# Five edits to a long one-core layer kernel: first norm and projections, narrow attention units, the start of the down projections, the second merge, NSA strips

## What was changed

Five places are edited at once. (1) The first 16 units of w_ada leave the ring and go through two side buffers in twelve groups; x is loaded first, in halves; the sum of squares is run on VectorE with two closing matmuls; h is made tile by tile, and the first four glu units are accumulated together, tile by tile, as h comes. Conv sums move from after qkv units 6 and 7 to after units 8 and 9. (2) In both attentions two narrow parts are joined into one unit: in the first the parts of 128 and 256 keys, in the second the two branches for query tiles 0 and 1; 16 units become 12, and 64 become 48. (3) The down projection takes its first unit's banks in another order. (4) The barrier after the second attention goes; the high and low parts of the RWKV branch are made in the last turns of the attention. (5) In the NSA stage small matmuls go two (or four) together between the big ones, with a second bank for the spreads.

```diff
+            sp.dma_start(X[:, 0:4, :], x_tiles[:, 0:4, :]).then_inc(s_x, 16)
+            sp.dma_start(X[:, 4:8, :], x_tiles[:, 4:8, :]).then_inc(s_mem, 16)
             sp.dma_start(CB, c_rows[:, :]).then_inc(s_c, 16)
+            sp.dma_start(CON[:], const[:, :]).then_inc(s_prm, 16)
             sp.dma_start(PRM[:], cols[:, :]).then_inc(s_prm, 16)
+            for j in range(2):
+                load_modulation(sp, 0, j)
             for j in range(W_SLOTS):
-                sp.dma_start(W[:, j, :], stream[j]).then_inc(w_full[j], 16)
+                sp.dma_start(W[:, j, :], stream[j + SHIFT["glu"]]).then_inc(w_full[j], 16)
+            for j in range(2, 4):
+                load_modulation(sp, 0, j)
+            for g in range(1, 4):
+                if g >= 2:
+                    sp.wait_ge(s_late, 4 * (g - 1))
+                for j in range(4):
+                    load_modulation(sp, g, j)
+            late_loads(sp, 0)
...
         def dve_front(dve):
-            for n in range(12):
-                modulate(n)
...
             for k in range(DT):
+                for j in (2 * k, 2 * k + 1):
+                    modulation(dve, j // 4, j % 4)
+                dve.wait_ge(s_late, 2 * k + 2)
+                V.tensor_tensor(MOD[...], MOD[...], b_ada ..., ALU.add).then_inc(s_dve, 1)
+                dve.wait_ge(s_dve, k + 1)
+                V.scalar_tensor_tensor(GM[:, 8 + k:9 + k], ...).then_inc(s_ev, 1)
+                if k == 0:
+                    dve.wait_ge(g_root, FIRST_NORM + 1)
+                    V.reciprocal(ST[:, 0, :], ST[:, 1, :]).then_inc(g_rec, 1)
+                    dve.wait_ge(g_rec, FIRST_NORM + 1)
                 V.tensor_tensor(H[:, k, :], X[:, k, :], ST[:, 0, :], ALU.mult).then_inc(f_hat, 1)
-                if k % 2:
-                    modulate(12 + k // 2)
...
+            late_modulation(dve, 1)
             dve.wait_ge(l_sum, 1)
...
-            late_modulation(dve, 1)
+            late_modulation(dve, 2)
...
         def pe_front(pe):
             for k in range(DT):
+                pe.wait_ge(f_h, k + 1)
+                for u in range(W_SLOTS):
+                    last = nc.tensor.matmul(psum[u][:, :], W[:, u, k * P:(k + 1) * P], h_tiles[k], start=(k == 0),
+                                            stop=(k == DT - 1))
...
+        def modulation(dve, g, j):
+            w, full, n = group(g)
+            at = group_unit(g, j)
+            dve.wait_ge(full[j], n)
+            nc.vector.scalar_tensor_tensor(w[:, j, :], w[:, j, :], 1.0, CB, ALU.mult, ALU.mult, accum_out=MOD[:, at:at + 1])\
+                .then_inc(s_late, 1)
...
+            units1 += [unit_of(pair, parts[0:2], True, False), unit_of(pair, parts[2:3], False, False),
+                       unit_of(pair, parts[3:4], False, True)]
...
+                if qi < 2:
+                    units2.append(unit_of(pair, parts, qi == 0, False))
+                else:
+                    units2 += [unit_of(pair, parts[0:1], False, False), unit_of(pair, parts[1:2], False, qi == 3)]
...
         def act_pairs(act, stage, units, out, first=None, tail=None):
+                        for m, part in sums_of(units, i, c):
+                            p = PB[stage][i % 4][c][:, part["at"]]
+                            last = nc.scalar.activation(p, p, ACT.Exp, scale=-1.0, bias=SM[:, m:m + 1],
+                                                        accum_out=SM[:, 16 + m:17 + m])
+                if tail is not None and n < i < n + TURN:
+                    tail(act, i - n - 1)
...
+        def act_y_high(act, i):
+            act_hi(act, YRP[0][4 * i:4 * i + 4], [YR[:, k, :] for k in range(4 * i, 4 * i + 4)])
+        def dve_y_low(dve, i):
+            if i < 4:
+                for k in (2 * i, 2 * i + 1):
+                    dve.wait_ge(s_act, BASE["mix2"].act + k + 1)
+                    nc.vector.tensor_tensor(YRP[1][k], YR[:, k, :], YRP[0][k], ALU.subtract).then_inc(s_dve, 1)
...
         def pe_down(pe, stage, up):
-            for j in range(2):
-                pe.wait_ge(s_ev, e0 + 2 * (j + 1))
-                part(j, 0, j, range(4, DT), start=(j == 0))
+            pe.wait_ge(s_ev, e0 + 2 * (FT - 1))
+            part(0, 0, 0, (4, 5, 6, 7, 0, 1), start=True)
+            part(1, 0, 1, (4,))
+            pe.wait_ge(s_prod, BASE[up].prod + FT)
+            part(0, 0, 0, (2, 3), start=True).then_inc(unit_done, 1)
+            part(1, 0, 1, (5, 6, 7, 0, 1, 2, 3)).then_inc(unit_done, 1)
             pe.wait_ge(s_ev, e0 + 2 * FT)
-            for j in range(2):
-                part(j, 0, j, range(4), start=(j == 0)).then_inc(unit_done, 1)
...
-            dve_pairs(dve, "attend2", units2, dve_out2)
-            stage_end(dve, "attend2")
+            dve_pairs(dve, "attend2", units2, dve_out2, dve_y_low)
...
-        MEAN_AT, VAR_AT, OUT_AT = 2, 6, 15
+        MEAN_AT, VAR_AT, OUT_AT = 1, (7, 9, 11, 13), 15
-        SPREAD_AT = {s: n for n, s in enumerate((23, 24, 25, 26, 29, 30, 31, 32, 36, 37, 38, 39))}
+        SPREAD_AT = {s: 2 * n for n, s in enumerate((24, 26, 29, 31, 36, 38))}
+        SPREAD_BANK = 5, 6
```

More of the change, by code:

```diff
@@ L71 @@
 for _name, _n in STREAM:
-    if _name != "cakv":
-        RING.append((_name, ADA_FIRST if _name == "ada" else _n))
+    if _name not in ("ada", "cakv"):
+        RING.append((_name, _n))
     for _after, _part in (("mixo1", "kv1"), ("down1", "kv2"), ("caq", "kv3")):
@@ L89 @@
     N_RING += _n
-assert N_RING % W_SLOTS == 0 and N_RING + ADA_LATE == N_UNITS
+assert N_RING % W_SLOTS == 0 and N_RING + ADA_FIRST + ADA_LATE == N_UNITS
 NSA_UNITS = 20
@@ L633, in pe_pairs @@
                             pe.wait_ge((b_act, b_dve)[i], 2)
-                        nc.tensor.matmul(psum[2 * (i % 2) + c][:, 0:u["nk"]], u["q"][c], u["k"][c], start=True,
-                                         stop=True).then_inc(p_sc, 1)
+                        for part in u["parts"]:
+                            last = nc.tensor.matmul(psum[2 * (i % 2) + c][:, part["at"]], part["q"][c], part["k"][c],
+                                                    start=True, stop=True)
+                        last.then_inc(p_sc, 1)
                 if i == 1 and first is not None:
@@ L647, in pe_pairs @@
                             pe.wait_ge(p_pt[c], a0 + j)
-                        for b in range(units[j]["nk"] // P):
+                        for b in range(units[j]["width"] // P):
                             last = nc.tensor.transpose(psum[4 + c][:, b * P:(b + 1) * P],
@@ L651, in pe_pairs @@
                         last.then_inc(p_tr, 1)
-                if blocks is not None and 8 <= i < 12:
-                    pe_block_turn(pe, i - 8)
+                if blocks is not None and 6 <= i < 10:
+                    pe_block_turn(pe, i - 6)
                 if i >= SUM:
@@ L680, in pe_pairs, with sums_of, act_pairs @@
                         pe.wait_ge(copied, a0 + j + 1)
[L681 to L687, removed]
+                    for part in u["parts"]:
+                        n_b, b0 = part["nk"] // P, part["at"].start // P
+                        closes = blocks is None or u["last"] and u["pair"] > 0 and part is u["parts"][-1]
+                        for b in range(n_b):
+                            for c in range(2):
+                                last = nc.tensor.matmul(bank[DH * c:DH * (c + 1), part["cols"]], part["v"][c][b],
+                                                        PT[stage][j % 2][c][:, (b0 + b) * P:(b0 + b + 1) * P],
+                                                        start=(blocks is None and b == 0), stop=(b == n_b - 1 and closes))
                     last.then_inc(p_pv, 1)
-        def act_pairs(act, stage, units, out, first=None):
+        def sums_of(units, i, c):
+            parts = units[i]["parts"]
+            return [(4 * (i % 4) + len(parts) * c + k, part) for k, part in enumerate(parts)]
+        def act_pairs(act, stage, units, out, first=None, tail=None):
             a0, n = BASE[stage].pair, len(units)
             for i in range(n + SUM + 2):
-                if first is None and 9 <= i < 13:
-                    act_block_copy(act, i - 9)
+                if first is None and 7 <= i < 11:
+                    act_block_copy(act, i - 7)
                 if TURN <= i < n + TURN:
                     j = i - TURN
-                    w = units[j]["nk"]
+                    w = units[j]["width"]
                     act.wait_ge(p_tr, 2 * (a0 + j) + 1)
@@ L726, in scores @@
                     dve.wait_ge(p_tr, 2 * (a0 + i - 4) + c + 1)
-                nc.vector.tensor_tensor_reduce(PB[stage][i % 4][c][:, 0:w], psum[2 * (i % 2) + c][:, 0:w], u["bias"][c],
-                                               -1.0, 3.0e38, ALU.add, ALU.min, SM[:, m:m + 1]).then_inc(p_max, 1)
+                for m, part in sums_of(units, i, c):
+                    last = nc.vector.tensor_tensor_reduce(PB[stage][i % 4][c][:, part["at"]],
```

(68 more changed lines are left out.)

196 lines of the change are left out of this document (92 added, 104 removed).

## The computation

```python
def first_block(x, c, ...):
    mod = silu(c) @ w_ada + b_ada                  # 6 x 1024 values, from 48 units of weights
    sh_m, sc_m, gt_m, sh_f, sc_f, gt_f = split(mod, 6)
    h = rms_norm(x, g_pre_mix) * (1 + sc_m) + sh_m # first norm and modulation
    z = h @ w_in + b_in                            # q, k, v, glu_a, glu_b, gates
    a = chunked_rel_attention(q, k, v, rel_bias) @ w_attn_o     # 8 heads
    u = causal_dwconv(glu_a * sigmoid(glu_b), w_dw, b_dw)       # 31 taps
    cb = silu(layer_norm(u)) @ w_conv_o + b_conv_o
    y = (sigmoid(gate_a) * a + sigmoid(gate_b) * cb) @ w_mix_o
    x = x + gt_m * rms_norm(y, g_post_mix)
    ...                                            # conv_ffn: up, 3 taps, gelu product, down
def second_block(x, mem, ...):
    # RWKV-7 mixer; NSA attention: selected and window branches, 16 heads, 64 wide
    s_s = q . k_sel * scale + bias ; p_s = softmax(s_s) ; o_s = p_s . v_sel
    s_w = q . k_win * scale + bias ; p_w = softmax(s_w) ; o_w = p_w . v_win
    out = gate[0] * o_c + gate[1] * o_s + gate[2] * o_w
    # merge of both branches, cross attention, conv_ffn_2 (up, taps, silu product, down)
```

## The kernel as it stood

| what | value |
|---|---|
| median of 3 runs (2433.46 to 2437.2) | 2436.0 us |
| profiled execution, its own time | 2437.35 us |
| its span in the profile | 2435.6 us |
| PE busy | 2303.1 us (95%) |
| DVE, ACT, POOL busy | 1120.2, 691.9, 1228.7 us |
| first projection's idle time before it, for ACT's H (L834) | 15.7 us |
| first small PE product's idle time before it, for a DMA | 20.1 us |
| chain that ended last | PE 74%, POOL 10%, issue 8%, DVE 5% |

### Profiler output for the unedited kernel

The page is one execution under the profiler, slowest core; times in us unless marked ns, Lnnn a source line. Parts: engine busy times, 40 slices in busy tenths (PEclk is TensorE's granted clock), DMA queues, the critical chain, the costliest instruction groups (busy, mean ns, idle before and its releaser), DMA issues.

```text
span 2435.6 us, 39710 instructions
## 1 busy us (share of the span) xinstructions
PE 2303.1 (95%) x15816; PEld 1677.2 (69%) x15816; DVE 1120.2 (46%) x1672; ACT 691.9 (28%) x1266; POOL 1228.7 (50%) x695
## 2 busy tenths in 40 slices
PE   4998999999999999998988998999999998999999
PEld 1445777688878754458875565666888776888777
DVE  5977664655530345653434334666225544222200
ACT  2115111333320224433323313773001231333200
POOL 1007887388877400000004433556778535788776
PEclk8999999999999999999999998999999998999999
DMA  7731543333322222210001231001234212322222
GB/s 275 256 99 33 197 164 104 99 96 99 98 86 95 87 86 69 70 64 4 5 4 37 85 125 65 2 2 44 96 98 133 80 60 69 95 95 95 95 90 100
DMA packets 62158, 216.52 MB, mean 89 GB/s; under 512 B 6849, under 2 KB 9034, under 8 KB 62018
## 3 DMA queue, kind: packets, MB, share of 16 engines
q1 hardware_dynamic: 48816, 175.61, 22.0%
q0 software_dynamic: 6448, 22.45, 2.6%
q10 hardware_dynamic: 6754, 16.43, 1.9%
HBM read 210.99 MB, written 9.76 MB: 91 GB/s over the span
## 4 chain that ended last, share of the span: by engine, by line
PE 74%; POOL 10%; issue 8%; DVE 5%; ACT 1%; DMA 1%; POOLq 0%; SPq 0%; DVEq 0%; ACTq 0%
PE banks L396 13%; PE banks L477 13%; PE banks L478 13%; PE banks L479 13%; POOL WH L432 5%; POOL WL_A L435 4%; PE banks L1727 3%; PE banks L1682 3%; PE banks L683 2%; PE banks L634 2%; PE banks L649 2%; PE banks L1338 1%; DMA W<-stream 1%; PE banks L519 1%; PE banks L2047 1%
## 5 line engine op out<-in xcount | busy, mean ns | idle before, releaser
L432 POOL TENSOR_TENSOR WH<-W,ZERO 128x1024 fp32r<-128x1024 f32 x218 | 423.1, 1941 | 349.4 <-PE banks L479 297.4
L435 POOL TENSOR_TENSOR WL_A<-W,WH 128x1024 fp32r<-128x1024 f32 x162 | 415.8, 2566 | 12.7
L396 PE MATMUL banks<-H,W 128*128 128x512 f32 x752 | 330.5, 598 | 16.9 <-ACT H L834 15.7
L477 PE MATMUL banks<-HF,WH 128*128 128x512 f32 x704 | 276.5, 393 | 7.2 <-DVE HF L596 7.2
L396 PEld LDWEIGHTS banks<-H,W 128*128 128x128 f32 x752 | 143.4, 192 | 200.7 <-issue 192.8
L478 PE MATMUL banks<-HF,WH 128*128 128x512 f32 x704 | 274.9, 390 | 0.0
L479 PE MATMUL banks<-HF,WL_A 128*128 128x512 f32 x704 | 274.7, 390 | 0.0
L467 POOL TENSOR_TENSOR WH<-W,ZERO 128x1024 fp32r<-128x1024 f32 x20 | 38.6, 1930 | 312.6 <-DVEq L380 203.7
L478 PE MATMUL banks<-HR,WH 128*128 128x512 f32 x416 | 166.9, 401 | 0.0
L477 PEld LDWEIGHTS banks<-HF,WH 128*128 128x128 f32 x704 | 132.5, 188 | 37.4 <-issue 8.5
L479 PEld LDWEIGHTS banks<-HF,WL_A 128*128 128x128 f32 x704 | 132.7, 188 | 28.0
(11 more groups left out here) (441 smaller groups left out, 4611.7 us busy)
## 6 DMA issues: line engine op xcount, KB each, us to landing
W<-stream SPq DMA_DIRECT2D x328, 512.0 KB, 3.5
BIG<-stream ACTq DMA_DIRECT2D x22, 512.0 KB, 6.1
BIG<-stream POOLq DMA_DIRECT2D x12, 512.0 KB, 6.7
bias_rows<-bias_lines POOLq DMA_DIRECT2D x1, 4096.0 KB, 23.5
BIG<-bias_rows POOLq DMA_DIRECT2D x1, 2816.0 KB, 14.2
X<-x_t POOLq DMA_DIRECT2D x1, 2048.0 KB, 16.4
bias_rows<-bias_lines POOLq DMA_DIRECT2D x1, 2048.0 KB, 20.4
BIG<-bias_rows POOLq DMA_DIRECT2D x1, 2048.0 KB, 11.4
```

Source lines behind the costliest of these rows:

```text
L396: last = nc.tensor.matmul(bank, W[:, slot, (lo + k) * P:(lo + k + 1) * P], r, start=(k == 0), stop=(k == len(rhs) - 1))
L432: nc.gpsimd.tensor_tensor(WH[:, half, :], W[:, slot, :], ZERO[:, 0:1].to_broadcast([P, D]), ALU.add)\
L435: nc.gpsimd.tensor_tensor(WL[stage][half], W[:, slot, :], WH[:, half, :], ALU.subtract)\
L477: nc.tensor.matmul(out_ap, w_hi, hi, start=start, stop=False)
```

## Measured

New time over old: 0.9719, so faster.

The changed kernel takes 2368.03 us (median of 4 runs, 2363.42 to 2369.3) against 2434.78 us for the kernel before on the same chip: a ratio of 0.9719, 95% interval 0.9699 to 0.9739, or 66.8 us less. 2400 us with 2382 to 2416 had been forecast: the right side, but little more than half of the gain.

A forecast was written before the change was run, and what follows sets the result against it. PE, busy 95% of the span, was taken as the bound; terms of minus 15, 10, 1, 5, 4 and 1 us summed to minus 36, giving 2400 us, range 2382 to 2416.

The forecast's parts named there:

- the ring: In the projections at the start: refilling the weight ring was to cost 2 us of the gain there.
- the second attention: Second attention stage: sixteen joins save three matmul starts of some 0.2 us each; minus 10 us.
- The front: Kernel start through projections: first tile at 23 us, 4.7 us per tile, four units done near 60, not 76; minus 15 us.
- the strips: Small matmuls of the NSA stage, taken together between the big ones; minus 1 us.
- down projections: Start of the down projection, twice in the kernel: 3.7 us lost at each start; minus 4 us together.
- the second merge: Merge after the second attention: PE idles 5.8 us at clock 0.88, RWKV parts burden the last turns; minus 5 us.
- the first attention: First attention stage: paced by GpSimd's scaling, which keeps its instructions; minus 1 us.
- Joined units that no longer fit the three turns: Slower case, second attention: 48 turns of 4 us, not 64 of 2.5; stage 192 us, kernel 2445 us; slower 0.04.

## Looking back

### Why the prediction was right on the side and wrong in size

The main cause of the measured 66.8 us is two of the five edits in about equal parts. The front alone (first norm, modulation and projections), put into the kernel before, gave 24.1 us; the regrouped small matmuls of the NSA stage (the strips) alone gave 23.7 us. The two down projections, the second merge and the second attention hold 21.8 us more by their stretches in the traces (9.9, 6.0 and 5.9), and the RWKV stage takes 3.5 back.

The strips were the step that failed most: they were put at 1 us, with no working. The stage fell by 22.6 us, from 217.9 to 195.3: 18.7 us of PE's busy time and 3.9 of its idle time. Three things are seen in it, none of which the forecast had looked for in the trace. First, a matmul that uses only 32 rows or 32 columns of PE's array runs side by side with a neighbour on other rows or columns. Twelve spreads of 32 rows cost 13.4 us of PE's time one by one and 6.8 us in pairs, eight sums over 32 columns 8.4 and 4.2 us, at the same length of each matmul. With the 128-row matmul put back between two 32-row ones, such a step was 1.2 us longer in the trace; as neighbours the two start 0.01 us apart, and in the two steps where both use the same 32 rows they stand one behind the other. The kernel before showed the effect already: twelve sums over 32 columns, issued four together, took 3.2 us. The Trainium skill, "TensorE: Matmul & The Clock Gate", Part 3: Packing small matmuls, says that matmuls at different 32-row or 32-column positions of the array are computed at the same time. This case's trace agrees: 0.01 us between two starts. Second, PE had stood idle for 3.9 us for a centring (a mean taken off a tile) that waited in VectorE's queue behind 6.1 us of copies, and then ran at the lower clock, a matmul of 1.02 us taking 2.08; all centrings now stand first. Third, VectorE's low parts took up to 2.2 us beside a split of GpSimd and 0.68 us alone; GpSimd now waits for them. That wait taken out again cost 2.1 us in its stretch, though not in the total. The overlap and the third point are shown by a run each; what the second is worth by itself is read from the wait alone.

The front had a wrong price and a wrong pace. The prediction said that the first tile of h would be ready at 23 us, an estimate without a row, and that each further one would take VectorE 4.7 us, so that four units would be done near 60 us and not 76, with 2 us for the ring: minus 15 (these steps give 14). PE did begin at 23.6 us, but a tile took VectorE 3.28 us, and the last was scaled by 46.3 us instead of 56. That is less than the 3.4 us that PE takes for a tile in four units, so PE ran without a gap and had the four units done at 53.4 us. The price of a sum, 1.7 us, was the mean of twelve other sums, of which some took 1.23 us and others, beside GpSimd's splits, 2.9 to 3.4; the sums that the change moves took 1.2 us each in the kernel before already. With the front alone the projections ended 22.6 us earlier, and the first attention was 2.2 us shorter. The same contention was a gain that the sum left out: in the kernel before those slow sums stood between the projections and the first scores, which VectorE began at 198.1 us; now it begins at 173.7. With two groups of sums put back the kernel was 8.8 us slower and VectorE began the scores at 182.7 us; there the last four sums took 1.2 us each, and the split fell on the four subtractions ahead of them, 6.35 us in place of 2.50. The Trainium skill, "SBUF — State Buffer", section Who interferes with whom, says that a VectorE instruction with two inputs in SBUF contends with a GpSimd instruction that reads SBUF, and that the order of issue decides which of the two is held up. The trace agrees: 1.23 us alone, up to 3.4 us beside a split, and 1.21 us for the one sum that began 0.2 us before its split.

The first attention was put at minus 1, because GpSimd's scaling keeps its instructions. All edits together bring the first merge 1.7 us further forward than the front alone, but the run with the front alone spent 3.4 us of this stage at a clock of 0.50 that the changed kernel did not, which can be all of it. So neither the size nor the reason is shown.

The down projections were put at minus 4, half the idle time of each, with no reason for the half. With the old order of banks put back, the kernel was 8.9 us slower. The new order lets PE work on six banks of the first unit before it needs the second, and frees the first unit's buffer after nine bank parts (one unit's matmuls into one bank) instead of twelve; in the first projection GpSimd begins the third unit's split 7.1 us after PE's first matmul, with the old order 12.1. PE's waits fell from 3.7 to 0.4 us in the first projection and from 4.0 to 0.7 in the second, and in the kernel before 3.4 us at the lower clock came after a wait in each; both projections together fell by 9.9 us. With the old order put back the clock fell in the first only: it was 5.0 us longer, and the second, at full clock, 3.4.

The second merge, with its barrier gone and the high and low parts of the RWKV branch made earlier, came out as forecast: minus 5 forecast, minus 6.0 in its gap. No run has this edit by itself. Its price was seen too. In the attention's last turns two low parts of the RWKV branch run beside GpSimd's splits and take 4.23 us, where a low part alone took 0.68 us in the NSA stage; a copy stands behind them, and PE waits 2.9 us for it.

```profile
1599.05 4.23 DVE L1189 TENSOR_TENSOR YR_LO<-BIG,YR_HI 128x512 fp32r<-128x512 f32 x2
```

The second attention was put at minus 10 and gave 5.9 us. The joins do save 1.0 us a pair of heads in the middle (18.07 to 17.08 us from pair to pair), and 7.5 us from the first pair to the last; the stretch from there to the end of the stage is 1.6 us longer, with the 2.9 us of the merge's price in it. No run has the joins by themselves. Joined units that no longer fit the three turns, the feared way to a slower kernel, did not show.

What was not forecast at all is where the lower clock falls. The RWKV stage, untouched, became 3.5 us longer with the clock at 0.50 in its last 14 us; over the span the mean granted clock rose from 0.981 to 0.985.

### What to carry to other kernels

Before a group of small matmuls is priced by its count, look at the rows and columns that each uses: neighbours on different 32-row or 32-column strips halved the busy time here (13.4 to 6.8 us), and one full-height matmul between two of them, or the same rows in both, undid it. A mean over a group of instructions is a price only if all of them ran in the same company: take the duration from a line of the timeline where the other engine is idle, then from one where it is busy (1.23 and 3.4 us here). Take it, too, from the very instructions that the change moves: theirs took 1.2 us, not the 1.7 of the group that was read. And a buffer freed earlier is worth nearly the whole wait that hung on it (3.4 us here), and more where the clock falls behind the wait (5.0 us).

### What the runs showed of the hardware that was not expected

Float32 matmuls in two passes overlap too: both passes of two 32-row ones start in pairs, at 1333.15 and 1333.16 us, then at 1333.68 and 1333.69. Sums over 32 columns that go to different 32 partitions of one PSUM bank overlapped in pairs as well (eight of them, 8.4 to 4.2 us). Stretches at half clock differ between nearly the same kernels by enough to hide 2 us: the unedited RWKV stage had 6.8 us of them before and took 405.6 us, 20.9 after and took 409.1, and 17.2 with one wait of another stage taken out, where it took 406.1.
